# The sampled tokens' down and output projections in four column groups of TensorE

### Which function is being tuned?

```python
def swiglu(x, w_up, w_down):                     # D_MODEL 1024, D_FF 2816
    gate, up = jnp.split(x @ w_up, 2, axis=-1)
    return (jax.nn.silu(gate) * up) @ w_down     # the down projection
...
def merge_branches(o_attn, o_ret, gr, ga, gb, w_attn_out, w_ret_out, w_o):
    ...
    merged = jax.nn.sigmoid(ga) * (o_attn @ w_attn_out) + jax.nn.sigmoid(gb) * (r @ w_ret_out)
    return merged @ w_o                          # the output projection
...
hs = layer_norm(ALPHA * hs + 0.5 * swiglu(hs, ffn1_w_up[l], ffn1_w_down[l]), ln1_g[l], ln1_b[l])
ms, kbs, vbs, ss = sample_mixers(hs, ...)
hs = layer_norm(ALPHA * hs + ms, ln2_g[l], ln2_b[l])
hs = layer_norm(ALPHA * hs + 0.5 * swiglu(hs, ffn2_w_up[l], ffn2_w_down[l]), ln3_g[l], ln3_b[l])
```

### What was edited?

For the sample tile, both functions now make the product in four pieces of 256 output columns. Piece `c` goes to PSUM partitions `32*c` to `32*c + 15` of one bank, so that it is made in another group of 32 array columns. The four pieces of one step of the sum are issued one after the other, each with its own load of the same 16 stationary columns. VectorE's addition to the residual reads the four pieces with four instructions. The other tiles are as before.

```diff
@@ down
                 e.wait_ge(*done("act", blk, which, us[-1]))
+                if t == SMP:
+                    b = take(("ln", n), ("ln_res", n))
+                    for j in range(NJ):
+                        for c in range(4):
+                            ins = e.matmul(ps[32 * c:32 * c + NS, b, 0:256], lhsT=actT[:, j, 0:NS], rhs=wdn[:, j, c * 256:(c + 1) * 256],
+                                           start=(j == 0), stop=(j == NJ - 1))
+                    ins.then_inc(*mark("ln_in", n))
+                    return
                 b = take_pair(("ln", n), ("ln_res", n))
@@ out_proj
                 e.wait_ge(*done("mT", blk, g, 7))
+                if t == SMP:
+                    b = take(("ln", n), ("ln_res", n))
+                    for f in range(8):
+                        for c in range(4):
+                            ins = e.matmul(ps[32 * c:32 * c + NS, b, 0:256], lhsT=mT[g % 2][:, f, 0:NS], rhs=wo[:, f, c * 256:(c + 1) * 256],
+                                           start=(f == 0), stop=(f == 7))
+                    ins.then_inc(*mark("ln_in", n))
+                    return
                 b = take_pair(("ln", n), ("ln_res", n))
@@ layer_norm (VectorE)
-                e.scalar_tensor_tensor(out=h, in0=bank2(C.bank.get(("ln", n), 0), P), scalar=LNC, in1=h, op0=ALU.mult,
-                                       op1=ALU.add).then_inc(*mark("ln_res", n))
+                if t == SMP:
+                    for c in range(4):
+                        q = hx[n % 3][0:P, c * 256:(c + 1) * 256]
+                        ins = e.scalar_tensor_tensor(out=q, in0=ps[32 * c:32 * c + P, C.bank.get(("ln", n), 0), 0:256], scalar=LNC, in1=q,
+                                                     op0=ALU.mult, op1=ALU.add)
+                    ins.then_inc(*mark("ln_res", n))
+                else:
+                    e.scalar_tensor_tensor(out=h, in0=bank2(C.bank.get(("ln", n), 0), P), scalar=LNC, in1=h, op0=ALU.mult,
+                                           op1=ALU.add).then_inc(*mark("ln_res", n))
```

### What did one profiled run look like?

One profiled execution on the slowest core, in us unless ns is written; L12 is line 12 of the kernel. 1 busy time (PEld: TensorE's weight loads), 2 busy tenths in 40 slices (PEclk: granted clock), 3 DMA queues, 4 the chain that ended last, 5 costly groups with the idle time before them and its releaser, 6 DMA issues.

```text
span 1598.4 us, 27871 instructions; the slowest of 8 cores (1585.0 to 1598.4 us)
## 1 busy us (share of the span) xinstructions
PE 1468.7 (92%) x9690; PEld 884.2 (55%) x9690; DVE 672.7 (42%) x1241; ACT 431.7 (27%) x939; POOL 398.2 (25%) x451
## 2 busy tenths in 40 slices
PE   3999999988799889789999999999979997999997
PEld 2666544555565556566446666445546554666543
DVE  0222155478644632122453221556883554222255
ACT  0111112467622221112001121126783232111100
POOL 1110111676422221111211100117662231110011
PEclk8999999999999999899999999999999999999999
DMA  9995294121951479772947962721059115993022
GB/s 143 148 194 97 35 192 146 62 53 30 160 106 54 130 184 183 156 150 70 169 139 157 172 108 46 173 94 48 9 102 161 69 66 147 145 159 53 3 106 79
DMA packets 56214, 179.74 MB, mean 112 GB/s; under 512 B 6104, under 2 KB 15736, under 8 KB 53488
## 3 DMA queue, kind: packets, MB, share of 16 engines
q0 software_dynamic: 28704, 102.80, 39.0%
q1 hardware_dynamic: 27376, 75.16, 15.0%
HBM read 250.71 MB, written 32.10 MB: 177 GB/s over the span
## 4 chain that ended last, share of the span: by engine, by line
PE 71%; DMA 12%; DVE 7%; issue 4%; POOL 4%; ACT 1%; SPq 0%; DVEq 0%; POOLq 0%; ACTq 0%
PE ps L421 33%; PE ps L432 20%; PE ps L659 8%; DMA ss<-Sp 6%; DMA wpr<-wpr 4%; PE ps L455 4%; PE ps L673 3%; DMA hT<-xt 2%; DVE mx L1104 1%; POOL mvL L1368 1%; DVE stL L1054 1%; DVE hx L1050 1%; PE ps L410 1%; DVE Ssc L1100 1%; PE ps L445 1%
## 5 line engine op out<-in xcount | busy, mean ns | idle before, releaser
L421 PE MATMUL ps<-hT,wup 128*128 128x384 bf16 (+2 forms) x4224 | 638.7, 315 | 33.1 <-DMA wup<-f1u 11.0
L421 PEld LDWEIGHTS ps<-hT,wup 128*128 128x128 bf16 x4224 | 418.9, 100 | 246.8 <-issue 51.6
L1070 DVE TENSOR_TENSOR actT<-sg,ps 128x384 bf16<-128x384 f32 (+2 forms) x264 | 135.0, 512 | 507.3 <-PE ps L421 498.5
L432 PE MATMUL ps<-wdn,actT 128*128 128x512 bf16 (+1 forms) x1496 | 325.5, 379 | 3.9 <-DVE actT L1070 3.9
L809 ACT ACTIVATE sg<-ps 128x384 f32<-128x384 f32 (+2 forms) x264 | 120.4, 457 | 576.3 <-PE ps L421 570.0
L432 PEld LDWEIGHTS ps<-wdn,actT 128*128 128x128 bf16 (+1 forms) x1496 | 144.7, 97 | 179.8 <-issue 6.6
L1368 POOL TENSOR_TENSOR mvL<-mvL,cst 128x1 f32<-128x1 f32 (+1 forms) x51 | 74.2, 1454 | 421.8 <-DVE mvL L1059 421.8
L1050 DVE SCALAR_TENSOR_TENSOR hx<-ps,hx 128x1024 f32<-128x1024 f32 (+1 forms) x51 | 62.4, 1223 | 190.5 <-PE ps L432 139.8
L659 PE MATMUL ps<-hT,wpr 128*128 128x384 bf16 (+2 forms) x768 | 129.9, 313 | 5.4 <-DMA wpr<-wpr 2.6
L659 PEld LDWEIGHTS ps<-hT,wpr 128*128 128x128 bf16 x768 | 75.0, 99 | 44.7 <-issue 7.4
L942 ACT ACTIVATE th<-ps 128x384 f32<-128x384 f32 (+2 forms) x96 | 43.7, 460 | 143.1 <-PE ps L659 142.7
(11 more groups left out here) (164 smaller groups left out, 1280.6 us busy)
## 6 DMA issues: line engine op xcount, KB each, us to landing
wup<-f1u POOLq DMA_DIRECT2D x44, 512.0 KB, 13.9
wup<-f2u POOLq DMA_DIRECT2D x44, 512.0 KB, 10.9
h<-hx SPq DMA_DIRECT2D x32, 512.0 KB, 2.6
hx<-h SPq DMA_DIRECT2D x32, 512.0 KB, 3.4
wpr<-wpr POOLq DMA_DIRECT2D x8, 1536.0 KB, 18.1
wdn<-f1d POOLq DMA_DIRECT2D x22, 512.0 KB, 16.7
wdn<-f2d POOLq DMA_DIRECT2D x22, 512.0 KB, 14.1
hx<-xp SPq DMA_DIRECT2D x16, 512.0 KB, 4.2
```

The source lines that it names most:

```text
L421: ins = e.matmul(ps[:, b, 0:n], lhsT=w[:, kc, hf, :], rhs=hT[:, kc, col:col + n], start=(kc == 0), stop=(kc == 7))
L432: ins = e.matmul(ps[0:P, b + dh, :], lhsT=actT[:, j, col:col + P], rhs=wdn[:, j, dh * 512:(dh + 1) * 512], start=(j == 0), stop=(j == NJ - 1))
L1070: e.tensor_tensor(out=actT[:, j, col:col + n], in0=sg[u % 2][:, 0:n], in1=ps[:, C.bank.get(("up", blk, which, u, 1), 0), 0:n], op=ALU.mult ...
```

### What were the times without the change?

| | before |
|---|---|
| median of 3 runs | 1605.97 us (1601.44 to 1677.34) |
| the profiled execution, its own time | 1599.98 us |
| its span on the slowest core, core 4 | 1598.4 us |
| spans of the 8 cores | 1585.0 to 1598.4 us |
| mean granted TensorE clock of core 4 | 0.973 of full speed |
| busy TensorE matmuls | 1468.7 us, 92% of the span, 9690 matmuls |
| busy weight loads | 884.2 us, 55% |
| busy VectorE, ScalarE, GpSimd | 672.7, 431.7, 398.2 us |
| chain that ended last, share of TensorE | 71% |
| of that, line 432 (down) and line 673 (output) | 20% and 3% |

### What was expected?

It took TensorE to set the pace in the down stages. The sample's 22.9 us would become 208 x 50 ns = 10.4 us, 12.5 us less, giving 1593.5 us; 8 times in 10 between 1585 and 1604 us.

### What happened to the run time?

Change in run time: -1.1%.

The kernel became 1.1% faster: ratio 0.9889, 95% interval 0.9843 to 0.9935, in the first comparison, and 0.9892 (0.9864 to 0.9920) in a second one beside more runs of the kernel before. The medians over all executions were 1586.97 us after and 1628.13 us before; in some executions one die ran at a lower clock and the time was far longer, and the ratio leaves those out. Of 1604.04 us, the median of before in the second comparison, 0.0108 is 17.3 us.

A forecast was written before the change was run, and what follows sets the result against it.

The forecast's parts named there:

- only the sample tile's 22.9 us are at stake: Sample tile's 88 down and 16 output-projection matmuls: 19.3 + 3.6 = 22.9 us of TensorE, 1.4% of the kernel.
- they lie on the path that sets the end: Down stages: TensorE sets the pace, so all 22.9 us count; in the last, VectorE had idled 3.25 us waiting.
- VectorE's four pieces stay hidden: Sample's addition and layer norm: slightly longer chain, layer norm 6.2 us, still hidden behind the next tile's 9.7 us of matmuls.
- column groups can work at once as row groups do: Sample's products: four sets of array columns could work at once, though the trace shows this for row groups only.
- The price of 50 ns for a pair of weight load and matmul: Sample's products: 208 pairs at 50 ns, 10.4 us, 12.5 us less.
- two rows that could not show it: Trace before: eight 256-column score matmuls, about 48 ns apart, and eight 128-column transposes, 56 ns apart; each eight took 0.61 us.
- The lower bound that the prediction named: Sample's products: floor of one 118 ns matmul time per set of four, 6.1 us, 16.8 us less.
- Which counts as no change: Whole kernel: forecast 0.8% faster, called no change; chance 0.95 within 2%, 0.02 faster and 0.03 slower by over 2%.
- The way to end slower: Sample's products: groups neither overlap nor hide loads, 208 x (118 + 98) ns = 44.9 us, 22 us more, 1628 us.

### Why was the prediction right about the place and too small in the sum?

The prediction was 1593.5 us, 12.5 us less than before; 17.3 us less was measured. The main cause, stated outright: four neighbouring matmuls in four different column groups run at once, so that a set of four 256-column matmuls costs 114 ns, about the time of one (118 ns on the full array), where the old pair of 512-column matmuls cost 440 ns. Over 52 sets the sample's products fell from 22.9 to 6.3 us of TensorE, and the kernel from before to after by 17.3 us (ratio 0.9892, interval 0.9864 to 0.9920). That it is the neighbourhood and not the narrow matmul is shown by one run: with the same 208 matmuls in the same groups, but all steps of one group ahead of the next, they took 19.4 us and the kernel was at 0.9978 of the time before (interval 0.9953 to 1.0003). No run tells the column group from the place in PSUM that a group's matmuls add to; that the group decides is argued from full-array transposes into different places, which still cost 56 ns for 128 columns, the pace of the array.

- **That only the sample tile's 22.9 us are at stake, and that they lie on the path that sets the end: right.** With the four groups one after the other, with two groups at once and with four at once, TensorE spared 3.5, 11.2 and 16.6 us in these products, and the kernel gained 3.5 (its interval includes zero), 10.3 and 17.3 us. In the last stage VectorE waits 3.25 us for TensorE before and after alike.
- **That VectorE's four pieces stay hidden: right.** The addition grew from 1.21 to 1.71 us, and the sample's layer norm in the first stage ended 2.9 us before TensorE had the next tile ready for VectorE.
- **That column groups can work at once as row groups do: right.** Two groups halved the products, to 11.7 us; four brought them to 6.3.
- **The price of 50 ns for a pair of weight load and matmul: wrong, and the term that made the gain too small.** The prediction took 208 pairs at 50 ns, 10.4 us. They cost 28.5 ns on average (88 pairs in 2.51 us), so 208 pairs are about 6 us, and the gain is near 17 us instead of 12.5. There is no such price for each pair: four pairs in four groups start within 0.02 us, and the next four about 110 ns after the first, the time of one 256-column matmul. The price came from two rows that could not show it. The transposes, 56 ns apart, stream 128 columns each on the full array, and at the 220 ns that 512 columns take, 128 columns take 55 ns. The score matmuls stream 256 columns each on half of the rows, and the 48 ns from one to the next, as the prediction read them, is a mean that hides pairs. These are the score matmuls under way in windows of the kernel before, from the first one on (window, its length, PE busy and count, granted clock, DMA share, GB/s):

```profile
1087.95:1087.96 0.01, 0.01 (x2) 1.00 0.00 0
1087.97:1088.05 0.08, 0.08 (x2) 1.00 0.00 0
1088.08:1088.16 0.08, 0.08 (x4) 1.00 0.00 0
1088.19:1088.22 0.03, 0.03 (x6) 1.00 0.00 0
```

Two start together, and the next two about 0.11 us later. Both rows were paced by their columns, not by issue or by their loads, and so gave only an upper bound on the price of a pair. The lower bound that the prediction named, one matmul time of 118 ns for each set, 16.8 us less in all, is what happened.

- **"Which counts as no change": badly put.** The gain is below 2%, but its interval, 0.9843 to 0.9935, leaves out 1: the change did make the kernel faster. The median of 1586.97 us lies near the lower end of the range given, 1585 to 1604 us.
- **The way to end slower, 22 us more with groups that neither overlap nor hide their loads: it did not happen.** With the groups one after the other, so that matmuls overlap only where the group changes, a load and a matmul together took about 110 ns inside a group and not the 118 + 98 ns of that case: the loads, listed at 90 ns, stay hidden there too. The products took 19.4 us, not 44.9.

On the mechanism the Trainium skill says, in "TensorE: Matmul & The Clock Gate", section "Part 3: Packing small matmuls — row/col tiling", that outputs put at different sets of 32 PSUM partitions land in different column groups whose matmuls run together, and it gives 2.38 times the pace for three groups of 512 columns with 32 output rows each. The trace agrees in kind: here two groups of 512 columns gave 22.9 / 11.7 = 1.96 times, and four of 256 gave 22.9 / 6.3 = 3.6 times.

### What carries over to other kernels?

Where a matmul's stationary operand has few columns (16 here, in groups of 32), so that few output rows come out, cut the streamed columns into pieces, give each piece its own 32 PSUM partitions, and issue the pieces as neighbours: for 16 rows, four groups made the product 3.6 times as fast, and the order of the loops alone decided whether the gain came. Ask of a price read from a trace what paced that row: a row paced by its columns says nothing about how fast shorter or overlapped work can be issued, and gives a bound and not an estimate. And look at single starts before dividing: a mean of 48 ns was pairs 110 ns apart.

### What did the runs show of the hardware that was not expected?

- Four weight loads and four matmuls, each in another column group, start within 0.02 us, and the next four about 110 ns after the first, though a load is still listed at 90 ns and a matmul at 273 ns. How closely more than four pairs could follow was not tried: the 256 columns set the pace here.
- Overlap does not need sets of four, and it reaches over several matmuls. With the groups one after the other, ten matmuls instead of six touched a 0.4 us window at a change of group. The trace lists the starts singly, 109 to 110 ns apart, then four times in twos 6 to 10 ns apart, then singly again. So four matmuls cost no time of their own at each change. The 88 matmuls of a down took 8.42 us, 96 ns apiece; the output projection of that kernel, with as many changes of group among 32 matmuls, took 2.4 us, 75 ns apiece.
- Going from the 16-column products back to the full array costs about 0.1 us, before the change as after it. After, the last small matmul began at 190.68 us and the first full one at 190.89, 0.20 us later, where sets came 0.11 us apart; before, the two were 0.31 us apart, where matmuls came 0.22 us apart. The engine's weight loads stood idle for 0.22 and 0.43 us there. The Trainium skill, "TensorEngine Tiling (Array Packing)", section "Key Properties", says that a change of tiling mode drains the engine. The pause agrees with that in kind, but no row tells which mode an instruction ran in; the next matmul began 0.07 us before the listed end of the last small one, 190.96, and such ends are modelled.
